# Receptance and value chunks of a projection as a third pair with seven block products

## The edit

The receptance chunk (the first of rwkv) and the value chunk are no longer direct: they become a pair of their own, the second of three. Direct are q, k and the other three rwkv chunks. The eight modulation sums, their bias and their spreading move to earlier chunks. The eight receptance tiles are shifted during the windows of the second and third pair, from the staging buffers of the pair.

```diff
-PAIRS_OF = D // NC5
+PAIR_COLS = ((COL_G, COL_G + NC5), (COL_R, COL_V), (COL_G + 2 * NC5, COL_G + 3 * NC5))
+PAIRS_OF = len(PAIR_COLS)
+MIXED = 1
-BIAS_AT = {(4, 2): range(4, 8), (4, 3): range(8, 12)}
-SHIFT_LATE = {(6, i + 3): (24 + i,) for i in range(2)}
-SUMS_AT = {(5, 1): range(0, 4), (5, 3): range(4, 8)}
-SUMS_OUT_AT = {(5, 2): range(0, 4), (5, 4): range(4, 8)}
-MOD_BEHIND = {1: (4,), 2: (5, 6), 3: (7, 8, 9), 4: (10,), 5: (11,)}
-MOD_AT = {(0, 7): 4, (1, 4): 5, (1, 7): 6, (2, 3): 7, (2, 5): 8, (2, 7): 9, (3, 7): 10, (4, 1): 11}
+BIAS_AT = {(2, 6): range(4, 8), (2, 7): range(8, 12)}
+SHIFT_LATE = {(4, i + 3): (16 + i,) for i in range(2)}
+MIXED_SHIFT = {10: (0, 1), 11: (2, 3), 15: (4, 5), 16: (6, 7)}
+SUMS_AT = {(3, 1): range(0, 4), (3, 3): range(4, 8)}
+SUMS_OUT_AT = {(3, 2): range(0, 4), (3, 4): range(4, 8)}
+MOD_BEHIND = {1: (4, 5), 2: (6, 7, 8, 9), 3: (10, 11)}
+MOD_AT = {(0, 5): 4, (0, 7): 5, (1, 2): 6, (1, 3): 7, (1, 5): 8, (1, 6): 9, (2, 3): 10, (2, 5): 11}
...
-        self.proj += [("v", 0, w_in[:, :, COL_V:COL_V + NC5])]
-        self.proj += [("rwkv", j, w_in[:, :, COL_R + j * NC5:COL_R + min((j + 1) * NC5, SHIFT)]) for j in range(-(-SHIFT // NC5))]
+        self.proj += [("rwkv", j, w_in[:, :, COL_R + j * NC5:COL_R + min((j + 1) * NC5, SHIFT)]) for j in range(1, -(-SHIFT // NC5))]
...
-                    m = fill - 1 - (16 + V_TILES)
+                    m = fill - 1 - 16
                     if 0 <= m < WIDE_TILES:
                         shift(m)
...
-                if w == 12:
+                for m in MIXED_SHIFT.get(w, ()):
+                    shift(RWKV_TILES + m)
+                if w == WINDOWS - 2:
...
+            pool.dma_start(mu_mixed, ins["shift_mu"][:, 0:NC5].partition_broadcast(P).rearrange("p a n -> p (a n)")).then_inc(sig("mu_in"), 16)
+            mix_tiles(RWKV_TILES, RWKV_TILES + TT // 2)
+            mix_tiles(RWKV_TILES + TT // 2, MIX_TILES)
```

More of the change, by code:

```diff
@@ L127, in __init__ @@
         self.proj = [(("q", "k")[j], 0, w_in[:, :, j * NC5:(j + 1) * NC5]) for j in range(2)]
-        self.proj += [("v", 0, w_in[:, :, COL_V:COL_V + NC5])]
-        self.proj += [("rwkv", j, w_in[:, :, COL_R + j * NC5:COL_R + min((j + 1) * NC5, SHIFT)]) for j in range(-(-SHIFT // NC5))]
-        self.gate = lambda p, role: w_in[:, (int(role[0]) - 1) * HK:int(role[0]) * HK, COL_G + (2 * p + int(role[1]) - 1) * NC5:COL_G + (2 * p + int(role[1])) * NC5]
+        self.proj += [("rwkv", j, w_in[:, :, COL_R + j * NC5:COL_R + min((j + 1) * NC5, SHIFT)]) for j in range(1, -(-SHIFT // NC5))]
+        self.block = lambda p, row, col: w_in[:, row * HK:(row + 1) * HK, PAIR_COLS[p][col]:PAIR_COLS[p][col] + NC5]
         self.order = mod[:4]
@@ L153, in load_raw @@
     def load_raw(self, sp, p, role):
-        sp.dma_start(self.raw(p, role), self.gate(p, role)).then_inc(self.sig(f"raw_{role}_in"), 16)
+        sp.dma_start(self.raw(p, role), self.block(p, int(role[0]) - 1, int(role[1]) - 1)).then_inc(self.sig(f"raw_{role}_in"), 16)
     def raw_arrived(self, eng, p, role):
@@ L242, in front @@
         out_buf = [stage[:, b, :] for b in range(3)] + spare + [mod_bc[:, 4, b * NC5:(b + 1) * NC5] for b in range(2)]
-        C11_BUF, C22_BUF = (0, 1, 2, 5), (6, 3, 4, 0)
+        C11_BUF = (0, 1, 2, 5)
+        C22_BUF = [C11_BUF if p == MIXED else (6, 3, 4, 0) for p in range(PAIRS_OF)]
+        mu_mixed = out_buf[6]
         block = ctx.enter_context(nc.Block("front"))
@@ L283, in out_count @@
         def out_count(b, p, second):
-            before = {0: 11, 1: 11, 2: 10}.get(b, 0)
-            return before + (2 * p + second if b == 0 else p)
+            uses = [(q, i) for q in range(PAIRS_OF) for i, bufs in enumerate((C11_BUF, C22_BUF[q])) if b in bufs]
+            staged = len(range(b, WIDE_TILES, 3)) if b < 3 else 0
+            return staged + sum(use < (p, second) for use in uses)
         def out_sig(b):
@@ L292, in gate_rows @@
             rows = slice((half * 4 + r) * P, (half * 4 + r + 1) * P)
-            return dram["gates"][rows, (2 * p + col) * NC5:(2 * p + col + 1) * NC5]
-        V_TILES, RWKV_TILES = TT, TT * -(-SHIFT // NC5)
+            if p == MIXED:
+                after = slice(rows.start + 1, rows.stop + 1)
+                return dram["v"][rows, :] if col else dram["p_rwkv"][after, 0:NC5]
+            first = PAIR_COLS[p][col] - COL_G
+            return dram["gates"][rows, first:first + NC5]
+        RWKV_TILES = TT * (-(-SHIFT // NC5) - 1)
+        MIX_TILES = RWKV_TILES + TT
         def rwkv_part(m):
-            num, i = m // TT, m % TT
+            num, i = (m // TT + 1) % (MIX_TILES // TT), m % TT
             return i, slice(num * NC5, min((num + 1) * NC5, SHIFT)), min((num + 1) * NC5, SHIFT) - num * NC5
@@ L304, in stage_place @@
         def stage_place(m):
-            b, n = (V_TILES + m) % 3, rwkv_part(m)[2]
+            if m >= RWKV_TILES:
+                r = m - RWKV_TILES
+                return out_buf[C11_BUF[r]] if r < 4 else u3[:, r - 4, :]
+            b, n = m % 3, rwkv_part(m)[2]
             lo = (m - WIDE_TILES) // 3 % 2 * n if m >= WIDE_TILES else 0
@@ L314, in shift_place @@
         def shift_place(m):
+            if m >= RWKV_TILES:
+                return spare[m % 2]
             return shifted[:, m % 2, 0:rwkv_part(m)[2]]
         def stored(m):
+            if m >= RWKV_TILES:
+                r = m - RWKV_TILES
+                return (out_sig(C11_BUF[r]), 16 * (out_count(C11_BUF[r], MIXED, 0) + 1)) if r < 4 else (sig("c21_out"), 64 * (MIXED + 1))
             if m >= WIDE_TILES:
                 return sig(f"narrow_out{(m - WIDE_TILES) % 6}"), 16 * ((m - WIDE_TILES) // 6 + 1)
-            return sig(f"staged_out{(V_TILES + m) % 3}"), 16 * ((V_TILES + m) // 3 + 1)
+            return sig(f"staged_out{m % 3}"), 16 * (m // 3 + 1)
         def qk_part(j, i):
@@ L396, in _, with mix_tiles @@
             pool.dma_start(mu_bc, ins["shift_mu"].partition_broadcast(P).rearrange("p a n -> p (a n)")).then_inc(sig("mu_in"), 16)
[L397 to L408, removed]
+            def mix_tiles(first, end):
+                for m in range(first, end + 1):
+                    if m < end:
+                        i, cols, n = rwkv_part(m)
+                        pool.wait_ge(*stored(m))
+                        if m >= 2:
+                            pool.wait_ge(sig(f"mix_out{m % 2}"), 16 * (m // 2))
+                        pool.dma_start(shift_place(m), dram["p_rwkv"][i * P:(i + 1) * P, cols]).then_inc(sig(f"prev_in{m % 2}"), 16)
+                    if m > first:
+                        i, cols, n = rwkv_part(m - 1)
+                        pool.wait_ge(sig("shift_sum"), m)
+                        pool.dma_start(dram["p_mix"][i * P:(i + 1) * P, cols], shift_place(m - 1)).then_inc(sig(f"mix_out{(m - 1) % 2}"), 16)
+            mix_tiles(0, RWKV_TILES)
             for b in range(2):
                 pool.wait_ge(sig(f"mix_out{b}"), 16 * RWKV_TILES // 2)
+            for b in (3, 4, 6):
+                pool.wait_ge(out_sig(b), 16 * out_count(b, MIXED, 0))
+            pool.dma_start(mu_mixed, ins["shift_mu"][:, 0:NC5].partition_broadcast(P).rearrange("p a n -> p (a n)")).then_inc(sig("mu_in"), 16)
+            mix_tiles(RWKV_TILES, RWKV_TILES + TT // 2)
+            mix_tiles(RWKV_TILES + TT // 2, MIX_TILES)
+            for b in range(2):
+                pool.wait_ge(sig(f"mix_out{b}"), 16 * MIX_TILES // 2)
         @block.vector
@@ L428, in shift @@
                 new, cur = shift_place(m), stage_place(m)
-                if m == 0:
-                    dve.wait_ge(sig("mu_in"), 16)
+                mixed = m >= RWKV_TILES
+                if m in (0, RWKV_TILES):
+                    dve.wait_ge(sig("mu_in"), 32 if mixed else 16)
                 dve.wait_ge(sig(f"prev_in{m % 2}"), 16 * (m // 2 + 1))
@@ L433, in shift @@
                 dve.wait_ge(sig("shift_diff"), m + 1)
-                tt(new, new, mu_bc[:, cols], ALU.mult).then_inc(sig("shift_scaled"), 1)
+                tt(new, new, mu_mixed if mixed else mu_bc[:, cols], ALU.mult).then_inc(sig("shift_scaled"), 1)
                 dve.wait_ge(sig("shift_scaled"), m + 1)
@@ L616, in evict @@
                     dve.wait_ge(sig("u4_sum"), n)
-                    b = C22_BUF[r]
+                    b = C22_BUF[p][r]
+                    if p > MIXED and r == 0:
+                        for q in range(2):
+                            dve.wait_ge(sig(f"mix_out{q}"), 16 * MIX_TILES // 2)
                     if out_count(b, p, 1):
@@ L649, in _ @@
                             tt(mod_dst(m)[row, :], mod_dst(m)[row, :], f_work[row, place, :], ALU.add).then_inc(sig("mod_biased"), 1)
-                    if (j, i) == (5, 4):
+                    if (j, i) == (3, 4):
                         dve.wait_ge(sig("g2_in"), 16)
@@ L655, in _ @@
                             op0=ALU.add, op1=ALU.mult).then_inc(sig("a2_ready"), 1)
-                    if (j, i) == (5, 6):
+                    if (j, i) == (3, 6):
```

(32 more changed lines are left out.)

## What the kernel has to compute

```python
h = rms_norm(x, norm1_g) * (1 + scale1) + shift1     # 1024 tokens x 1024 features, float32
p = h @ w_in                                         # 1024 x (512 q, 512 k, 512 v, 8, 1792 rwkv, 2048 gates)
q, k, v, f_logit, p_rwkv, gate_logit = split(p)
o_fox = fox_attention(q, k, v, log_sigmoid(f_logit + b))
prev = shift p_rwkv down by one row
o_rwkv = rwkv7_branch(p_rwkv + (prev - p_rwkv) * shift_mu)
g_fox, g_rwkv = split(sigmoid(gate_logit))
x = x + gate1 * ((g_fox * (o_fox @ w_out_fox) + g_rwkv * (o_rwkv @ w_out_rwkv)) @ w_o)
# then a mixture of 32 experts; shift1 ... gate2 are the six parts of silu(c) @ ada_w + ada_b
```

## Where the time went without the edit

| what | us |
|---|---|
| time, median of 3 runs | 1734.81 (1733.86 to 1738.09) |
| the profiled execution: its time, its span | 1735.84, 1734.1 |
| TensorE (PE) busy | 1603.0 (92%) |
| VectorE (DVE) busy | 851.0 (49%) |
| ScalarE (ACT) busy | 488.0 (28%) |
| PE waiting for DVE L548 in 60 to 560 us | 4.0, once |

### One profiled run, no edit

One profiled execution on the slowest core, in us unless ns is written; L12 is line 12 of the kernel. 1 busy time (PEld: TensorE's weight loads), 2 busy tenths in 40 slices (PEclk: granted clock), 3 DMA queues, 4 the chain that ended last, 5 costly groups with the idle time before them and its releaser, 6 DMA issues. The chain is left out here.

```text
span 1734.1 us, 33929 instructions
## 1 busy us (share of the span) xinstructions
PE 1603.0 (92%) x14226; PEld 1166.4 (67%) x14226; DVE 851.0 (49%) x1351; ACT 488.0 (28%) x921; POOL 355.2 (20%) x703
## 2 busy tenths in 40 slices
PE   5999999999989996898989999979999999899996
PEld 5688887878877883677877878845555555454542
DVE  4655456797546765677856455671111111111114
ACT  1642111133326773554542132231000000000002
POOL 1100011120002003466742011111222222121211
PEclk9999999999998996888989999989999999999998
DMA  9357766524248711313164433486999999999987
GB/s 330 144 184 277 255 207 225 190 70 135 84 146 217 174 52 56 72 44 80 25 204 153 151 100 111 176 351 263 372 423 424 422 423 422 424 421 420 386 331 301
DMA packets 144713, 400.67 MB, mean 231 GB/s; under 512 B 49108, under 2 KB 65543, under 8 KB 127025
## 3 DMA queue, kind: packets, MB, share of 16 engines
q1 hardware_dynamic: 114306, 330.88, 51.7%
q0 software_dynamic: 15504, 41.34, 6.5%
q10 hardware_dynamic: 14752, 26.29, 4.1%
HBM read 344.89 MB, written 64.18 MB: 236 GB/s over the span
## 5 line engine op out<-in xcount | busy, mean ns | idle before, releaser
L3274 PE MATMUL psum<-w,ex_x_t 128*64 128x256 f32 x1376 | 156.9, 384 | 7.5 <-DMA w<-in_exp_w 6.6
L3274 PEld LDWEIGHTS psum<-w,ex_x_t 128*64 128x64 f32 x1376 | 97.6, 138 | 60.6 <-DMA w<-in_exp_w 10.0
L3434 DVE TENSOR_TENSOR ex_sig_m<-psum,ex_sig_m 128x256 f32<-128x256 f32 x32 | 13.6, 425 | 241.1 <-ACT ex_sig_m L3398 241.1
L3398 ACT ACTIVATE ex_sig_m<-psum 128x256 f32<-128x256 f32 x32 | 12.3, 384 | 388.0 <-PE psum L3274 388.0
L192 PE MATMUL psum<-w_even,h_hi 128*128 128x512 f32 (+1 forms) x320 | 117.7, 368 | 0.0
L193 PE MATMUL psum<-w_even,h_lo 128*128 128x512 f32 (+1 forms) x320 | 117.7, 368 | 0.0
L191 PE MATMUL psum<-w_even,h_hi 128*128 128x512 f32 (+1 forms) x320 | 117.7, 368 | 0.0
L3319 PE MATMUL psum<-w,ex_hid_t 128*64 128x512 f32 x336 | 81.8, 631 | 7.1 <-issue 6.6
L3179 POOL TENSOR_TENSOR ex_spare<-neghalf 128x1 f32<-128x1 f32 x79 | 14.9, 189 | 348.2 <-DVE ex_y L3444 344.1
L3444 DVE TENSOR_TENSOR ex_y<-psum,mod_bc 128x512 f32<-128x512 f32 x32 | 22.1, 692 | 125.4 <-PE psum L3319 125.4
L3274 PE MATMUL psum<-w_mixed,ex_x_t 128*64 128x256 f32 x640 | 71.9, 381 | 1.8 <-DMA w_mixed<-in_exp_w 1.2
(11 more groups left out here) (575 smaller groups left out, 3913.2 us busy)
## 6 DMA issues: line engine op xcount, KB each, us to landing
w<-in_exp_w SPq DMA_DIRECT2D x64, 2048.0 KB, 37.0
w_mixed<-in_exp_w SPq DMA_DIRECT2D x31, 2048.0 KB, 29.4
w_ring<-in_ada_w SPq DMA_DIRECT2D x12, 2048.0 KB, 10.8
w_ring<-in_w_in SPq DMA_DIRECT2D x6, 2048.0 KB, 11.7
w_ring<-in_w_in SPq DMA_DIRECT2D x9, 1024.0 KB, 5.6
qk<-stage_r ACTq DMA_DIRECT2D x16, 512.0 KB, 7.5
bl_gates<-gates SPq DMA_DIRECT2D x8, 1024.0 KB, 4.8
w<-pair_rows SPq DMA_DIRECT2D x16, 512.0 KB, 10.8
```

Source lines behind the costliest of these rows:

```text
L3274: last = mm(ps[h * MAIN:(h + 1) * MAIN, j * FH:(j + 1) * FH], x_t[:, k, 0:MAIN], w[:, k, h * FH:(h + 1) * FH], start=(k == 0), stop=(k == ...
L3434: nc.vector.tensor_tensor(sigm[:], ps[:, 0:n], sigm[:], ALU.mult).then_inc(sig(f"silu_{kind}"), 1)
```

## Forecast, written ahead of the run

TensorE was taken to bound the time around the change; -10.9 us of matmuls, +25 of idle time, +2 of clock and -4 of waiting gave +12 us, so 1747 us, range 1733 to 1759.

## On the chip

The kernel now needs 0.8% more time.

The changed kernel takes 1746.89 us (median of 19 runs, 1740.1 to 1760.75) against 1733.74 us (19 runs, 1725.2 to 1750.03): a ratio of 1.008, 95% interval 1.0055 to 1.0105. It is slower by about 13 us. The profiled execution took 1743.29 us, with a span of 1741.5 us (1734.1 before).

What follows compares the result with a forecast made beforehand.

Steps and rivals of the forecast that it cites:

- The saving: In the third pair replacing two direct chunks: 48 fewer TensorE matmuls at 0.226 us, worth 10.9 us if TensorE never waits.
- The wait: Before the next chunk's second tile: TensorE idles about 25 us for biased rows, some 4 at the key chunk's end.
- The weight of its parts: On VectorE: sums make the key chunk's last low part about 20 us later; seven shifts, two sums and bias additions follow.
- The order of TensorE's work: Before the next chunk's second tile, due near 200 us: TensorE needs all eight biased rows, with a chunk less of room.
- The clock: After TensorE's idle stretch: the clock comes back late, costing about 2 us more.
- VectorE less behind: After the idle stretch: VectorE has caught up, so 4 us of TensorE waiting should mostly go.
- The sum: Over the whole kernel: -10.9 + 25 + 2 - 4 = +12 us, slower.

## Looking back

### Why the prediction was right

The main cause of the 13 us is one wait of TensorE: 24.2 us before the product that spreads the modulation rows, which VectorE finished at 227.6 us of the span while TensorE stood ready at 203.5. With VectorE's part of the sixteen wide shifts left out, and every sum whole, that wait fell to 3.4 us, and the mark where attention begins came at 514.1 us instead of 538.8 (523.3 before the change). So the shifts standing ahead of the bias additions in VectorE's queue are the cause; the sums packed ahead of them have a share, in that they make the first shift late.

- **The saving.** The prediction counted 48 matmuls at 0.226 us, 10.9 us, all of it on the path while TensorE doesn't wait. That held: TensorE's busy time fell by 17.5 us (overlapping durations), and once the shifts were out, attention began 9.2 us earlier than before the change, although TensorE's waits between 60 us and that mark were 15.5 us against 12.7 before. Its own work up to there had become about 12 us shorter.
- **The wait.** About 25 us were forecast, some 4 of them at the end of the key chunk, with the key chunk 20 us late, the first shift near 187 and the rows near 225. Measured: 24.2 us at the spreading and 3.2 us at the end of the key chunk, together 27.4; the key chunk 18 us late, the first shift at 188.3, the rows at 227.6. The path was read rightly: sums, key chunk's stores, shift factors, seven shifts, bias, spreading.
- **The weight of its parts.** Here the prediction leaned too much on the sums. With the four sums of the key chunk cut to a quarter of their operations the rows came 7.9 us earlier, but TensorE did too, and 21.7 us of wait stayed; with all eight cut so, 14.6 us stayed, though the first shift then started 17.4 us earlier. And the packed sums alone, with the value chunk still third among the direct chunks, cost 1.5 us at the spreading and gave 1736.5 us against 1735.4, no difference that can be told. From the first shift to the last bias addition the changed kernel takes 39.3 us: some 14.5 of seven shifts, 12.0 of two sums, 5.6 of bias additions and 7.1 of waits for read-backs. With the sums cut it took 42.3 us, 19.5 of them waits: a shift can't run before its tile is made, stored and read back into one of two buffers, and from one store to the next shift in the same buffer went 7.5 us at the start of the changed kernel's shifts and 11.4 us there. The value chunk had been the stretch in which VectorE had sums and no shifts, and the change took it out of the direct chunks.
- **The order of TensorE's work.** The prediction named the place of the spreading ("before the second tile of the next chunk"). It is where the loss shows, not what makes it: with the spreading four tiles later that wait fell to 2.0 us, 15.1 us of waits for VectorE, or for ScalarE behind it, came back at the second half of the spreading, in the last, half as wide direct chunk and in the first pair, and the kernel took 1749.1 us. VectorE reached the first pair's third window only 2.2 us earlier.
- **The clock.** About 2 us were put down to it. Behind the wait of 24.2 us the granted clock is 0.51 from 227 to 231 us (the lower of the two levels of 1.2 and 2.4 GHz) and 1.00 after that, and the first half of the spreading took 5.33 us; with the shifts left out it took 3.70 us, behind a wait of 3.4 us and at 1.00. That is 1.6 us, and fits the size. The length of a wait alone doesn't decide it: with the spreading four tiles later the first half took 5.40 us behind a wait of 2.0 us.
- **VectorE less behind.** The 4 us of waiting in the first pair were to go; 2.3 us of them stayed, so 1.7 were gained.
- **The sum.** +12 us were forecast; +15.5 us stood at the start of attention and 13 us between the medians. With the measured terms, and 1.1 us less of small waits at the spreading and at the attention, the sum is -10.9 + 27.4 + 1.6 - 1.7 - 1.1 = +15.3 us, which accounts for the mark. So two terms were each some 2 us too favourable, and that 1747 us met the median of 1746.89 so closely is luck. The third pair's windows, with the eight receptance tiles shifted in them, cost TensorE no wait.

The Trainium skill, "DVE: scalar operands, raw-bit mode, write accounting and state across instructions", section "Flops that outlive an instruction", says that VectorE's queue is one queue worked in order. By that rule the bias additions can't pass a shift that waits for its read-back, and the trace agrees: with the shifts out they ran at 201.67, straight behind the last sum, instead of at 218.55 and 224.77.

What stays open: leaving the shifts out took away their work (about 2.1 us each) and their waits together, so the two weren't told apart. No run moved the bias additions or the last two sums ahead of the shifts, or gave the shifts more buffers, so whether the third pair can be had with its shifts and without the wait was not tried.

### What to carry to other kernels

Work saved on the busiest engine counts only if the engines that feed it can do theirs in the shorter time: before a stretch is shortened, lay the helper engine's queue out in order, with its waits for transfers, up to the next point where the busy engine needs its result. Moving that point back is no cure when the helper is late for everything behind it too. And ask of each stretch that is taken away what other engines did there in peace.

### What the runs showed of the hardware

Cutting an engine's own work need not shorten its chain: with 9.4 us less VectorE work between the first shift and the bias, the stretch went from 39.3 to 42.3 us, the time going into waits for read-backs of up to 9.65 us. And the wait for one engine can be named after another: with the spreading placed later, 14.1 us of waits name ScalarE, which was itself waiting for VectorE, before the two long ones 7.47 us for a staging buffer and 14.55 us for a block sum.
